# A hybrid convolution layer on eight cores: own buffers for the last half of x and the last sums of squares, and a new order of the engines

### What does this kernel compute?

```python
h = rmsnorm(x)                                        # over 1024 channels
a_val, a_gate, b_gate, c_gate, b_in = split(h @ w_in) # 5 x 512 columns
ua = causal_dwconv31(a_val * sigmoid(a_gate)) + bias
ya = beta_a * silu(head_layernorm(ua))
yb = beta_b * b_gate * causal_dwconv3(c_gate * b_in)
x  = x + concat(ya, yb) @ w_out                       # stage 1 ends here
h  = rmsnorm(x)
gate, val = split(causal_dwconv3(h @ w_up))           # 2 x 2816 columns
x  = x + (silu(gate) * val) @ w_down
y  = rmsnorm(x)                                       # and the new states of the three convolutions
```

### What was edited?

The last half of x (`LAST`, half 1) gets a buffer of its own in the place of `L`, the filter matrices, and so do the last chunk's sums of squares for the second norm; both now wait for the last filter matmuls, which are the last to read `L`, instead of for earlier rows. The load is issued ahead of two other transfers in SyncE's list. The lists of TensorE, ScalarE, VectorE and GpSimd are reordered, where stage 1 ends and also at its start and in places between. No work is added or taken away. The diff, with the middle of the lists cut:

```diff
-    L = A_.bf16(A_.take(8192), 128 * 32).rearrange("p (m n) -> p m n", m=128)
+    o_L = A_.take(8192)
+    L = A_.bf16(o_L, 128 * 32).rearrange("p (m n) -> p m n", m=128)
...
+
+    xr_last = rows4(o_L)
...
     def sums(kind, i):
 
-        return A_.f32(o_sume if (kind, i) == (1, 1) else o_sum[kind], CW)
+        o = o_sum[kind]
+        if (kind, i) == (1, 1):
+            o = o_sume
+        if (kind, i) == (2, LAST):
+            o = o_L + 16 * CW
+        return A_.f32(o, CW)
...
     def xr_rows(i, h):
 
-        return xr[(2 * i + h) % 3][:, 0:4 * CHUNKS[i][0]]
+        return (xr_last if (i, h) == (LAST, 1) else xr[(2 * i + h) % 3])[:, 0:4 * CHUNKS[i][0]]
...
# TensorE, the first lines of the order and the last ones
-        cb(); N(1,0); A(0,0,'g'); A(0,0,'v'); A(0,1,'g'); A(0,1,'v'); N(1,1); A(0,2,'g'); A(0,2,'v'); A(0,3,'g'); A(0,3,'v'); A(1,0,'g'); A(1,0,'v')
-        A(1,1,'g'); A(1,1,'v'); A(1,2,'g'); A(1,2,'v'); A(1,3,'g'); A(1,3,'v'); B(0,0,'c'); B(0,0,'i'); B(0,0,'g'); B(0,1,'c'); B(0,1,'i')
...
-        O(5,4); O(5,5); O(5,6); O(5,7); U(1,0,0,0); U(1,0,0,1); U(1,0,1,0); U(1,0,1,1); U(2,0,0,0); N(2,5); U(2,0,0,1); U(2,0,1,0); U(2,0,1,1)
-        U(0,1,0,0); U(0,1,0,1); U(0,1,1,0); U(0,1,1,1); S(0); U(1,1,0,0); U(1,1,0,1); U(1,1,1,0); U(1,1,1,1); S(1); U(2,1,0,0); U(2,1,0,1)
-        U(2,1,1,0); U(2,1,1,1); S(2)
+        cb(); N(1,0); A(0,0,'g'); A(0,0,'v'); A(0,1,'g'); A(0,1,'v'); A(0,2,'g'); N(1,1); A(0,2,'v'); A(0,3,'g'); A(0,3,'v'); B(0,0,'c'); B(0,0,'i')
+        A(1,0,'g'); A(1,0,'v'); A(1,1,'g'); A(1,1,'v'); A(1,2,'g'); A(1,2,'v'); A(1,3,'g'); A(1,3,'v'); B(0,0,'g'); B(0,1,'c'); B(0,1,'i')
+        B(0,1,'g'); B(0,2,'c'); B(0,2,'i'); B(0,2,'g'); B(0,3,'c'); B(0,3,'i'); B(0,3,'g'); B(1,0,'c'); cv(0,0); cv(0,1); ce(0,0); B(1,0,'i')
...
+        O(4,5); O(4,6); O(4,7); U(0,0,0,0); U(0,0,0,1); O(5,0); O(5,1); O(5,2); N(2,4); O(5,3); U(0,0,1,0); U(0,0,1,1); O(5,4); O(5,5); O(5,6)
+        O(5,7); U(1,0,0,0); U(1,0,0,1); U(1,0,1,0); U(1,0,1,1); N(2,5); U(2,0,0,0); U(2,0,0,1); U(2,0,1,0); U(2,0,1,1); U(0,1,0,0); U(0,1,0,1)
+        U(0,1,1,0); U(0,1,1,1); S(0); U(1,1,0,0); U(1,1,0,1); U(1,1,1,0); U(1,1,1,1); S(1); U(2,1,0,0); U(2,1,0,1); U(2,1,1,0); U(2,1,1,1); S(2)
# ScalarE
-        cbc(); sq(1,0,0); sq(1,0,1); sq(1,1,0); rt(1,0); sq(1,1,1); tab_silu(); th(0,0); th(0,1); tab_root(); rt(1,1); tab_silu(); th(0,2); th(0,3)
-        th(1,0); th(1,1); th(1,2); th(1,3); bc(0,0); bg(0,0); bc(0,1); bg(0,1); bc(0,2); bg(0,2); bc(0,3); bg(0,3); bc(1,0); yc(0,0); yc(0,1)
...
-        tab_silu(); ug(0,0); sq(2,5,0); uc(0,0,1); sq(2,5,1); uc(1,0,0); uc(1,0,1); ug(1,0); tab_root(); rt(2,5); uc(2,0,0); uc(2,0,1); uc(0,1,0)
-        tab_silu(); ug(2,0); uc(0,1,1); sr(0,0); sr(0,1); sr(0,2); s0(0,0); s0(0,1); ug(0,1); uc(1,1,0); sf(0); uc(1,1,1); sr(1,0); sr(1,1); sr(1,2)
+        cbc(); sq(1,0,0); sq(1,0,1); sq(1,1,0); sq(1,1,1); rt(1,0); tab_silu(); th(0,0); th(0,1); th(0,2); tab_root(); rt(1,1); tab_silu(); th(0,3)
+        bc(0,0); th(1,0); th(1,1); th(1,2); th(1,3); bg(0,0); bc(0,1); bg(0,1); bc(0,2); bg(0,2); bc(0,3); bg(0,3); bc(1,0); yc(0,0); sq(1,2,0)
...
+        tab_silu(); ug(0,0); sq(2,5,0); uc(0,0,1); sq(2,5,1); uc(1,0,0); uc(1,0,1); tab_root(); rt(2,5); tab_silu(); ug(1,0); uc(2,0,0); uc(2,0,1)
+        uc(0,1,0); ug(2,0); uc(0,1,1); sr(0,0); sr(0,1); sr(0,2); s0(0,0); s0(0,1); ug(0,1); uc(1,1,0); sf(0); uc(1,1,1); sr(1,0); sr(1,1); sr(1,2)
# VectorE
-        setup(0); setup(1); wc_half(); fold(1,0,0); fold(1,0,1); ss(1,0); fold(1,1,0); m1(0,0); m1(0,1); m1(0,2); m1(0,3); m1(0,4); m1(0,5); m1(0,6)
-        m1(0,7); fold(1,1,1); mkL(0); ss(1,1); uu(0,0); mkL(1); uu(0,1); mkL(2); m1(1,0); m1(1,1); m1(1,2); m1(1,3); uu(0,2); m1(1,4); m1(1,5)
-        m1(1,6); uu(0,3); m1(1,7); mkL(3); uu(1,0); uu(1,1); uu(1,2); uu(1,3); z(0,0); tp(0,0,1); tp(0,0,2); bo(0,0); z(0,1); tp(0,1,1); tp(0,1,2)
...
-        xa(5,3); m2(4,0); m2(4,1); m2(4,2); m2(4,3); m2(4,4); m2(4,5); m2(4,6); m2(4,7); ut(0,0,1,1); ut(0,0,1,2); xa(5,4); xa(5,5); xa(5,6)
-        xa(5,7); ut(1,0,0,1); ut(1,0,0,2); ss(2,5); ut(1,0,1,1); ut(1,0,1,2); m2(5,0); m2(5,1); m2(5,2); m2(5,3); m2(5,4); m2(5,5); m2(5,6); m2(5,7)
+        setup(0); setup(1); wc_half(); fold(1,0,0); fold(1,0,1); fold(1,1,0); ss(1,0); mkL(0); mkL(1); m1(0,0); m1(0,1); m1(0,2); m1(0,3); m1(0,4)
+        m1(0,5); m1(0,6); m1(0,7); fold(1,1,1); mkL(2); ss(1,1); uu(0,0); uu(0,1); mkL(3); uu(0,2); m1(1,0); m1(1,1); m1(1,2); uu(0,3); m1(1,3)
+        m1(1,4); m1(1,5); m1(1,6); m1(1,7); z(0,0); tp(0,0,1); tp(0,0,2); uu(1,0); uu(1,1); uu(1,2); uu(1,3); bo(0,0); z(0,1); tp(0,1,1); tp(0,1,2)
...
+        xa(5,3); m2(4,0); m2(4,1); m2(4,2); m2(4,3); m2(4,4); m2(4,5); m2(4,6); xa(5,4); ut(0,0,1,1); xa(5,5); ut(0,0,1,2); xa(5,6); xa(5,7)
+        m2(4,7); ut(1,0,0,1); ss(2,5); ut(1,0,0,2); ut(1,0,1,1); ut(1,0,1,2); m2(5,0); m2(5,1); m2(5,2); m2(5,3); m2(5,4); m2(5,5); m2(5,6); m2(5,7)
# GpSimd
             if h == 0:
                 p = 0 if (kind, i) == (1, 2) else i - 1
-                if p >= 0:
+                if (kind, i) == (2, LAST):
+                    e.wait_ge(s_cv[0], n2(LAST, 2))
+                    e.wait_ge(s_cv[1], n2(LAST, 3))
+                elif p >= 0:
                     e.wait_ge(s_m[kind], n8(p, 7))
# SyncE
             m = 2 * i + h
             if m == 0:
                 e.wait_ge(d_u4[0], 256)
-            if m > 2:
+            if (i, h) == (LAST, 1):
+                e.wait_ge(s_cv[0], n2(LAST, 2))
+                e.wait_ge(s_cv[1], n2(LAST, 3))
+            elif m > 2:
                 e.wait_ge(s_m[2], n8((m - 3) // 2, 4 * ((m - 3) % 2) + 3))
                 e.wait_ge(d_x2s[m % 3], 16 * (m // 3))
...
-        st_ncao(); x2s(2,0); x2s(2,1); ldxr(3,1); ldxr(4,0); sp(5); st_nca(); x2s(3,0); x2s(3,1); ldxr(4,1); ldxr(5,0); st_ncb(); x2s(4,0); x2s(4,1)
-        ldhs(0); ldhs(1); ldhs(2); ldhs(3); ldhs(4); x2s(5,0); ldxr(5,1); x2s(5,1); st_ncf(0)
+        st_ncao(); x2s(2,0); x2s(2,1); ldxr(3,1); ldxr(4,0); sp(5); st_nca(); x2s(3,0); x2s(3,1); ldxr(4,1); ldxr(5,0); ldxr(5,1); st_ncb()
+        x2s(4,0); x2s(4,1); ldhs(0); ldhs(1); ldhs(2); ldhs(3); ldhs(4); x2s(5,0); x2s(5,1); st_ncf(0)
```

More of the change, by code:

```diff
@@ L604, in N3 @@
             e.matmul(ps[:, b, 0:w], lhsT=On_r, rhs=sq7, start=False, stop=True).then_inc(s_N3, 1)
-        cb(); N(1,0); A(0,0,'g'); A(0,0,'v'); A(0,1,'g'); A(0,1,'v'); N(1,1); A(0,2,'g'); A(0,2,'v'); A(0,3,'g'); A(0,3,'v'); A(1,0,'g'); A(1,0,'v')
-        A(1,1,'g'); A(1,1,'v'); A(1,2,'g'); A(1,2,'v'); A(1,3,'g'); A(1,3,'v'); B(0,0,'c'); B(0,0,'i'); B(0,0,'g'); B(0,1,'c'); B(0,1,'i')
-        B(0,1,'g'); B(0,2,'c'); B(0,2,'i'); B(0,2,'g'); B(0,3,'c'); B(0,3,'i'); B(0,3,'g'); B(1,0,'c'); B(1,0,'i'); cv(0,0); cv(0,1); ce(0,0)
@@ L608, in _ @@
[L608 to L623, removed]
@@ new lines, in _ @@
+        B(0,1,'g'); B(0,2,'c'); B(0,2,'i'); B(0,2,'g'); B(0,3,'c'); B(0,3,'i'); B(0,3,'g'); B(1,0,'c'); cv(0,0); cv(0,1); ce(0,0); B(1,0,'i')
+        B(1,0,'g'); ce(0,1); va(0,0); B(1,1,'c'); va(0,1); B(1,1,'i'); B(1,1,'g'); cv(0,2); cv(0,3); B(1,2,'c'); B(1,2,'i'); N(1,2); ce(0,2)
+        ce(0,3); B(1,2,'g'); B(1,3,'c'); va(0,2); va(0,3); B(1,3,'i'); B(1,3,'g'); A(2,0,'g'); A(2,0,'v'); cv(1,0); cv(1,1); ce(1,0); A(2,1,'g')
+        ce(1,1); A(2,1,'v'); va(1,0); va(1,1); A(2,2,'g'); A(2,2,'v'); A(2,3,'g'); A(2,3,'v'); cv(1,2); cv(1,3); ce(1,2); O(0,0); ce(1,3); va(1,2)
@@ new lines, in _ @@
+        O(0,1); va(1,3); O(0,2); O(0,3); O(0,4); O(0,5); O(0,6); O(0,7); B(2,0,'c'); N(1,3); B(2,0,'i'); B(2,0,'g'); B(2,1,'c'); B(2,1,'i'); cv(2,0)
+        cv(2,1); A(3,0,'g'); A(3,0,'v'); ce(2,0); ce(2,1); A(3,1,'g'); A(3,1,'v'); N(2,0); va(2,0); A(3,2,'g'); A(3,2,'v'); va(2,1); A(3,3,'g')
+        A(3,3,'v'); B(2,1,'g'); cv(2,2); B(2,2,'c'); cv(2,3); B(2,2,'i'); B(2,2,'g'); ce(2,2); ce(2,3); B(2,3,'c'); B(2,3,'i'); B(2,3,'g'); va(2,2)
+        va(2,3); O(1,0); O(1,1); N(1,4); O(1,2); O(1,3); O(1,4); O(1,5); O(1,6); O(1,7); cv(3,0); cv(3,1); B(3,0,'c'); A(4,0,'g'); A(4,0,'v')
@@ new lines, in _ @@
+        ce(3,0); ce(3,1); A(4,1,'g'); A(4,1,'v'); N(2,1); va(3,0); A(4,2,'g'); A(4,2,'v'); va(3,1); A(4,3,'g'); A(4,3,'v'); cv(3,2); B(3,0,'i')
+        B(3,0,'g'); cv(3,3); B(3,1,'c'); B(3,1,'i'); B(3,1,'g'); B(3,2,'c'); B(3,2,'i'); B(3,2,'g'); ce(3,2); ce(3,3); B(3,3,'c'); B(3,3,'i')
+        B(3,3,'g'); va(3,2); va(3,3); O(2,0); O(2,1); N(1,5); O(2,2); O(2,3); O(2,4); O(2,5); O(2,6); O(2,7); cv(4,0); cv(4,1); B(4,0,'c')
+        A(5,0,'g'); A(5,0,'v'); ce(4,0); ce(4,1); A(5,1,'g'); A(5,1,'v'); N(2,2); va(4,0); A(5,2,'g'); A(5,2,'v'); va(4,1); A(5,3,'g'); A(5,3,'v')
@@ new lines, in _ @@
+        B(4,0,'i'); B(4,0,'g'); cv(4,2); cv(4,3); B(4,1,'c'); B(4,1,'i'); B(4,1,'g'); B(4,2,'c'); B(4,2,'i'); B(4,2,'g'); ce(4,2); ce(4,3)
+        B(4,3,'c'); B(4,3,'i'); B(4,3,'g'); va(4,2); va(4,3); O(3,0); O(3,1); O(3,2); O(3,3); O(3,4); O(3,5); O(3,6); O(3,7); cv(5,0); cv(5,1)
```

(35 more changed lines are left out.)

### What did one profiled run look like?

One profiled execution on the slowest core, in us unless ns is written; L12 is line 12 of the kernel. 1 busy time (PEld: TensorE's weight loads), 2 busy tenths in 40 slices (PEclk: granted clock), 3 DMA queues, 4 the chain that ended last, 5 costly groups with the idle time before them and its releaser, 6 DMA issues.

```text
span 782.6 us, 14797 instructions; the slowest of 8 cores (778.5 to 782.8 us)
## 1 busy us (share of the span) xinstructions
PE 748.1 (96%) x4948; PEld 402.8 (51%) x4948; DVE 551.5 (70%) x717; ACT 379.3 (48%) x565; POOL 259.3 (33%) x315
## 2 busy tenths in 40 slices
PE   0999999999999999999999999999999999999996
PEld 0576665656556643544544544544544444444556
DVE  3847376777784778999899899899899505434345
ACT  2428777755854654555555555555555303111113
POOL 5015354342434442543443443443443300000000
PEclk9999999999999999999999999999999999999998
DMA  8999564644795950432242232232132580314023
GB/s 195 165 208 202 190 179 127 196 126 126 146 204 133 201 185 28 64 56 35 30 62 32 31 61 32 32 56 36 30 53 34 107 272 1 138 64 148 28 81 135
DMA packets 47880, 82.78 MB, mean 106 GB/s; under 512 B 9520, under 2 KB 32560, under 8 KB 47664
## 3 DMA queue, kind: packets, MB, share of 16 engines
q1 hardware_dynamic: 40368, 55.61, 24.9%
q0 software_dynamic: 6624, 25.69, 21.1%
q10 hardware_dynamic: 816, 0.56, 0.2%
HBM read 79.92 MB, written 19.71 MB: 127 GB/s over the span
## 4 chain that ended last, share of the span: by engine, by line
PE 84%; DMA 5%; DVE 3%; SPq 3%; issue 3%; ACT 1%; DVEq 0%; ACTq 0%
PE ps L550 38%; PE ps L588 20%; PE ps L444 12%; PE ps L526 8%; SPq L1356 3%; PE ps L565 3%; DMA arena<-xt 3%; DMA arena<-arena 3%; PE ps L487 2%; DVE arena L919 1%; DVE arena L930 1%; PE ps L509 0%; PE ps L502 0%; PE ps L492 0%; DVE arena L943 0%
## 5 line engine op out<-in xcount | busy, mean ns | idle before, releaser
L550 PE MATMUL ps<-arena 128*128 128x512 bf16 x1408 | 308.4, 378 | 2.9 <-DVE arena L930 1.2
L1042 DVE SCALAR_TENSOR_TENSOR arena<-ps,arena 128x1020 f32<-128x1020 f32 x176 | 222.4, 1277 | 31.1 <-ACT arena L755 21.9
L550 PEld LDWEIGHTS ps<-arena 128*128 128x128 bf16 x1408 | 135.0, 97 | 166.1 <-issue 4.4
L444 PE MATMUL ps<-arena 128*128 128x384 bf16 (+1 forms) x960 | 160.2, 322 | 7.8 <-DVE arena L919 5.8
L588 PE MATMUL ps<-arena 128*128 128x512 bf16 (+2 forms) x880 | 162.6, 347 | 0.0
L1275 POOL TENSOR_TENSOR arena<-arena 128x1020 bf16<-128x1020 f32 x44 | 103.7, 2357 | 123.1 <-DVE arena L1042 113.2
L755 ACT ACTIVATE arena<-ps,arena 128x1020 f32<-128x1020 f32 x88 | 97.7, 1110 | 92.6 <-PE ps L550 89.9
L444 PEld LDWEIGHTS ps<-arena 128*128 128x128 bf16 x960 | 91.5, 99 | 68.6 <-issue 16.9
L588 PEld LDWEIGHTS ps<-arena 128*128 128x128 bf16 x880 | 83.1, 98 | 78.5 <-issue 0.7
L1059 DVE TENSOR_TENSOR arena<-ps,arena 128x512 f32<-128x512 f32 (+2 forms) x40 | 24.4, 610 | 92.6 <-PE ps L588 92.6
L799 ACT ACTIVATE arena<-arena 128x512 f32<-128x512 f32 (+2 forms) x39 | 22.3, 572 | 127.3 <-DVE arena L1059 127.3
(11 more groups left out here) (97 smaller groups left out, 566.8 us busy)
## 6 DMA issues: line engine op xcount, KB each, us to landing
arena<-xt SPq DMA_DIRECT2D x20, 768.0 KB, 8.6
arena<-wup POOLq DMA_DIRECT2D x22, 512.0 KB, 6.2
x2d<-arena SPq DMA_DIRECT2D x10, 768.0 KB, 3.9
arena<-arena SPq DMA_DIRECT2D x64, 97.8 KB, 3.0
arena<-x2d SPq DMA_DIRECT2D x3, 2048.0 KB, 21.1
yt<-arena SPq DMA_DIRECT2D x6, 1024.0 KB, 4.2
arena<-wdn POOLq DMA_DIRECT2D x11, 512.0 KB, 6.4
arena<-winb POOLq DMA_DIRECT2D x4, 768.0 KB, 25.5
```

The lines of the kernel that those rows point to most:

```text
L444: ins = e.matmul(ps[:, b, 0:n], lhsT=wt[:, k, off:off + 128], rhs=hT[i % 2][:, k, 0:n], start=(k == 0), stop=(k == 7))
L550: ins = e.matmul(ps[:, b, :], lhsT=wv[:, k, 128 * gv:128 * gv + 128], rhs=h2T[:, k, c0:c0 + 512], start=(k == 0), stop=(k == 7))
L1042: e.scalar_tensor_tensor(out=ac, in0=ps[:, b:b + 2, k:k + OW], scalar=wf(j, gv, k), in1=ac, op0=ALU.mult, op1=ALU.add).then_inc(s_ut, 1)
```

### How fast was the old version?

| what | value |
|---|---|
| measured time, median of 3 | 784.9 us |
| the profiled execution's own time | 785.18 us |
| its span on core 0, the slowest of 8 (778.5 to 782.8) | 782.8 us |
| TensorE busy | 748.1 us (96%) |
| VectorE busy | 551.5 us (70%) |
| ScalarE busy | 379.3 us (48%) |
| GpSimd busy | 259.3 us (33%) |
| the chain that ended last: TensorE, DMA, VectorE | 84%, 5%, 3% |
| stage 2 in the main, 311 to 611 us: TensorE busy of 300 | 298.35 us |

### What did the forecast say?

The prediction took TensorE, busy 96% of the span, to set the time. It summed 784.9 + 4.9 - 0.7 - 3.7 = 785.4 us, plus about 0.6 us, to 786.0 us, range 783.8 to 788.5.

### Did it help?

Change in run time: +0.31%.

| | before | after |
|---|---|---|
| measured time, median of 8 runs each | 784.97 us | 787.45 us |
| ratio, 95% interval | | 1.0031 [1.0021, 1.0040] |
| the profiled execution | 785.18 us | 786.84 us |
| spans of the eight cores | 778.5 to 782.8 us | 781.5 to 784.9 us |

The change makes the kernel 0.3% slower. The ratios leave out runs in which a die ran at a lower granted clock, and they are not the quotient of the medians.

A forecast was written before the change was run, and what follows sets the result against it.

The forecast's parts named there:

- the delay of the first projection: Start: ScalarE's squares of chunk 1's second half precede the first root, so TensorE's first projection begins 4.9 us later.
- 0.7 us of it come back: Between 20 and 36 us: two groups of B(0,0) fill a gap where TensorE waited for chunk 1's rows, regaining 0.7 us.
- the spread of u and the weights of B: After the start: these come no sooner while TensorE asks for them earlier, adding about 0.6 us.
- own way to the other side: Later stage 1 waits shrink, the start costs only 2 us, the end gives 3.7 us: 783.2 us; faster by over 0.2%: 0.10.
- all three waits of TensorE at the end of stage 1: End of stage 1: waits for the addition, last root and last normalised rows all go, 1.96 + 0.54 + 1.19 = 3.7 us.

### Why was the prediction right in its direction and wrong in two of its terms?

The measured outcome: 787.45 us against 784.97 us, ratio 1.0031 [1.0021, 1.0040]. The prediction was 786.0 us with a range of 783.8 to 788.5 us. The range holds the outcome, but the larger chance, 0.5, went to a change within 0.2%, and 0.4 to the slower side that came.

**The main cause is one exchanged pair of calls at the start.** ScalarE runs its list in order. The change puts the squares of chunk 1's second half ahead of the first root. In the changed kernel these squares wait for a load and begin at 19.4 us or later on every core. In the kernel before, the root's input is ready near 15 us, and TensorE's first projection stands behind the root. That exchange alone, made in the kernel before, took 788.45 us (ratio 1.0034 [1.0019, 1.0050]); the whole new start alone took 787.33 us (1.0028 [1.0012, 1.0043]); the full change with the root back in front and VectorE's first calls as before took 783.85 us (0.9997 [0.9981, 1.0013]). The prediction named this cause, and it had the delay of the first projection nearly right: 4.9 us forecast, 4.56 us on the core whose loads landed alike in both traces (core 5), 4.05 us on the mean of the eight.

**What the delay costs was put too high.** The prediction let 0.7 us of it come back and added 0.6 us for the spread of u and the weights of B, for 4.8 us in all. On core 5, 0.85 us came back at chunk 1's rows and 1.08 us at four later waits. TensorE's delay was 2.5 us at 166 us there, and 2.1 us on the mean of the eight cores. The 0.6 us had the wrong sign: three cores waited 0.22 to 0.92 us for the spread of u before, and none does after the change; no core waits for the weights of B in either. That wait appears, 0.48 to 2.46 us on all eight cores, only when the root is put back in front in the changed kernel. The prediction's own way to the other side, in which the delayed start costs only 2 us, had this term about right.

**What the end gives back was put far too high.** The prediction let all three waits of TensorE at the end of stage 1 go, 3.7 us: 1.96 us for the additions on the last half of x, 0.54 us for the last root and 1.19 us for the last normalised rows. The kernel with only the buffers and the new end took 784.3 us, ratio 0.999 [0.997, 1.001]. Three things failed in that step:

- The waits of 0.54 and 1.19 us do not come from the load: they are there on all eight cores of before, also on the three that do not wait for the load. They come from the order of the last sum, root and rows, and from how long the rows take. In the full change two waits of 1.09 and 1.08 us stand in their place, for the last sum and the last rows. The last eight rows take 6.46 us instead of 8 x 0.54 = 4.3 us, as they did before (6.43 us). One of them takes 2.76 us beside a multiplication of GpSimd of 2.35 us that begins 0.01 us ahead of it; that this multiplication is the reason was not tried by a run.
- The wait of 1.96 us was that of the slowest core. Three of the eight cores (2, 3 and 5) had no such wait at all, and one of them, core 2, was only 0.4 us shorter than the slowest (782.4 and 782.8 us). On core 5 the waits at the end of stage 1 grew from 1.75 to 2.09 us through the change; on the mean of the eight cores they shrank from 2.4 to 2.1 us.
- Part of the win was taken by a new collision. GpSimd's additions of the last squares now run beside VectorE's rows of chunk 4 (the multiplications that give the normalised rows), on all eight cores. Seven rows take 6.11 us; with the additions held back they take 3.79 us, and one wait of 1.6 us stands in place of the two. That gain did not show in the time, 787.33 us (ratio 1.0034 [1.0021, 1.0047]). With the buffers alone the load was long there, and TensorE still waited 1.91 us for the addition to x behind these rows.

The Trainium skill's page "SBUF — State Buffer" (section "Who interferes with whom") says that a VectorE instruction with two SBUF inputs contends with a GpSimd instruction that reads SBUF. The traces agree: with the buffers alone, a row with two such inputs took 2.20 us instead of 0.61 us beside an addition of 1.81 us that began 0.02 us ahead of it. The same section says that the order of issue, not the shape of the operation, decides who blocks. The starts in the traces do not show that: on core 0 of before the addition also began 0.02 us ahead of a row (283.50 and 283.52 us), and there the addition was held, while the row took its 0.61 us.

**The sum.** Forecast: + 4.8 us at the start, - 3.7 us at the end, + 1.1 us. Between the slowest cores of the two traces: + 2.6 us at the start (a projection of chunk 3 at 165.23 us before, 167.85 us after), - 0.5 us from there to the last mark of stage 1 (308.66 to 310.75 us), + 2.1 us, which is the difference of their spans, 782.8 and 784.9 us. The start was put 2.2 us too high and the gain at the end 3.2 us too high. The two errors have opposite signs, and it is by this luck that the range held. In that - 0.5 us lies also a wait of 1.0 us for VectorE at 219 us, which the slowest core before did not have; four other cores had 0.3 to 0.9 us of it before the change too, so it is not put down to the change.

The kernel with the buffers alone, at 786.47 us (ratio 1.0012 [0.9996, 1.0029]), came out above the one with the new end as well (0.999 [0.997, 1.001]). The intervals overlap, but the traces give an account. With the buffers alone the rows are stretched and the additions to x still stand behind two taps, and TensorE waits 3.6 to 3.7 us at the end of stage 1 on every core. With the new end the additions go ahead of the taps, and it waits 1.6 to 2.2 us. In the kernel before it is 2.4 us on the mean.

### What carries over to other kernels?

On an engine that runs its list in order, look at what each call waits for, before asking how long it takes: a call of 1.5 us whose load lands late, put ahead of the first link of the chain, delayed TensorE's first projection by 4.6 us. When a delay near the start of a kernel that TensorE bounds is priced, take off the waits that come behind it: here 4.6 us of delay cost 2.5 us. Look at such waits on every core and not on the slowest alone. And a buffer that removes a wait also removes the order that the wait enforced; ask which engine then starts earlier, and beside whom.

### What did the runs show of the hardware that was not expected?

Which of VectorE and GpSimd is held where both read SBUF is not fixed by the engines. Before, on seven of eight cores, GpSimd's addition began within a series of VectorE's rows and was held through the rest of the series, 3.37 us instead of 1.81 us, while no row was slowed (4.31 or 4.32 us for eight). On the eighth core it came through after one more row, in 2.31 us, and the rows took 5.87 us. After the change it came through at once on all eight. In both kernels the addition begins 2.62 us after the first row (280.88 and 283.50 us before, 284.59 and 287.21 us after), so the starts do not tell the two apart.

The traces of the other kernels have the same few outcomes. With the buffers of before (the kernel before, the new start alone, the exchanged pair alone) the addition never came through at once: on 24 cores it took 3.36 to 3.38 us 16 times and 2.3 us 8 times. With the buffers of after (the full change, the buffers alone, the new end, the root put back) it came through at once on 24 of 32 cores, took 2.3 us on five and 2.83 or 2.84 us on three; on these three, all of the kernel with the new end, no row was slowed. So the outcome goes with the buffers more than with the order of the calls, and it can differ between cores of one execution. What decides it was not tried.
